# Seven pairs of places for the weights of chunks with features on rows, and forty idle products in place of five, in a three-layer kernel

## The diff under test

The first part replaces the one shift of the chunks of layout "feat" with a pair, one shift for the high and one for the low weights, taken in turn from a list of seven by the chunk's number among the feat chunks. The second part replaces the five idle products of "mix_rows" with forty of five shapes (eight each): 128 or 32 stationary columns, and 512, 384 or 256 moving columns, in the rounded type and on `x_lo` and `x_hi`. The idle product in `mix_turn` stays.

```diff
--- before.py
+++ after.py
@@ -124,7 +124,7 @@
         self.by_tokens = False
         self.room = 2 * self.size if order == "beside" else self.size
         self.off = 0
-        self.shift = 0
+        self.shift = (0, 0)
         self.home = None
         self.full = nk == 4
         self.ahead_of = None
@@ -668,8 +668,10 @@
             if p.home is None:
                 p.home = p.n % 2
 
+        shifts = ((80, 112), (112, 80), (112, 112), (80, 96), (112, 96), (80, 0), (112, 0))
+        feat = [c for c in chunks if c.layout == "feat"]
         for p in pieces:
-            p.shift = 80 if p.chunk.layout == "feat" else 0
+            p.shift = shifts[feat.index(p.chunk) % len(shifts)] if p.chunk.layout == "feat" else (0, 0)
 
         def room_of(p):
 
@@ -679,30 +681,30 @@
                 return b_hi[:, :], b_lo[:, :]
             return w_hi[:, p.home, :], w_lo[:, p.home, :]
 
-        def place(p, e):
+        def place(p, e, low):
 
             if p.home in (0, 1):
-                return p.off + e + (p.off + e) // HALF * SLACK + p.shift
+                return p.off + e + (p.off + e) // HALF * SLACK + p.shift[low]
             return p.off + e
 
         def weights_of(p):
 
-            def tiles(b):
-                return [b[:, place(p, k * p.cols):place(p, k * p.cols) + p.cols] for k in range(p.nk)]
-            return [tiles(b) for b in room_of(p)]
+            def tiles(low, b):
+                return [b[:, place(p, k * p.cols, low):place(p, k * p.cols, low) + p.cols] for k in range(p.nk)]
+            return [tiles(low, b) for low, b in enumerate(room_of(p))]
 
         def split_views(p, k0, k1):
 
 
 
             r = raw[:, p.slot, k0 * p.raw // p.nk:k1 * p.raw // p.nk]
-            at = place(p, k0 * p.cols)
-            parts = [b[:, at:at + (k1 - k0) * p.cols] for b in room_of(p)]
+            ats = [place(p, k0 * p.cols, low) for low in range(2)]
+            parts = [b[:, at:at + (k1 - k0) * p.cols] for at, b in zip(ats, room_of(p))]
             if p.order == "pairs":
                 return [(r.rearrange("p (k f t) -> p k t f", t=2, f=P),
                          *[v.rearrange("p (k t f) -> p k t f", t=2, f=P) for v in parts])]
             if p.order == "beside":
-                both = room_of(p)[0][:, at:at + 2 * p.size].rearrange("p (k c n) -> p k c n", k=p.nk, c=2)
+                both = room_of(p)[0][:, ats[0]:ats[0] + 2 * p.size].rearrange("p (k c n) -> p k c n", k=p.nk, c=2)
                 return [(r.rearrange("p (k n) -> p k n", k=p.nk), both[:, :, 0, :], both[:, :, 1, :])]
             if p.order == "twice":
                 r = r.rearrange("p (k s) -> p k s", k=p.nk)
@@ -1140,7 +1142,7 @@
                         for x in (hi, lo):
                             for j in range(4):
                                 k = 4 * h + j
-                                ins = pe.matmul(acc[32 * j:32 * j + 32, c.pair, 0, ts], w_hi[:, p.home, place(p, 0) + 32 * k:place(p, 0) + 32 * k + 32].bitcast(F32), x[:, k, ts].bitcast(F32),
+                                ins = pe.matmul(acc[32 * j:32 * j + 32, c.pair, 0, ts], w_hi[:, p.home, place(p, 0, 0) + 32 * k:place(p, 0, 0) + 32 * k + 32].bitcast(F32), x[:, k, ts].bitcast(F32),
                                                 start=(h == 0 and x is hi), stop=(h > 0 and x is lo), skip_group_check=True)
                 else:
                     wh, wl = weights_of(p)
@@ -1250,7 +1252,10 @@
                 elif kind == "rows_of":
                     rows_of(*i)
                 elif kind == "mix_rows":
-                    keep_busy(aux[:, 3, :], BUSY_MIX[0])
+                    for m, n, at in ((P, 512, 0), (32, 512, 0), (P, 512, 32), (32, 256, 0), (P, 384, 0)):
+                        for _ in range(8):
+                            ins = pe.matmul(aux[0:m, 3, 0:n], x_lo[:, 7, 0:m], x_hi[:, 0:4, :].rearrange("p k s -> p (k s)")[:, at:at + n], start=True, stop=True)
+                    own(ins)
                 elif kind == "mix_turn":
                     mix_turn(i)
                 elif kind == "ret_scores":
```

## The program it belongs to

```python
def first_block(x, positions, w_in_even, ..., ln_g, ln_b):
    for i in range(DEPTH):
        if i % 2 == 0:
            y = retention_mla_layer(x, positions, w_in_even[j], ..., w_out_even[j])
        else:
            y = moba_layer(x, positions, w_in_odd[j], w_out_odd[j])
        x = layer_norm(DN_ALPHA * x + y, ln_g[i], ln_b[i])
    return x

def second_block(x, norm_mix_w, w_in, ..., w_out, norm_mlp_w, w_ff1, w_ff2, norm_final_w):
    hn = rmsnorm(h, norm_mix_w[i])
    proj = hn @ w_in[i]
    ...
    h = h + jnp.concatenate([att, ssd], axis=-1) @ w_out[i]
    hn = rmsnorm(h, norm_mlp_w[i])
    h = h + jnp.square(jax.nn.relu(hn @ w_ff1[i])) @ w_ff2[i]
    return rmsnorm(h, norm_final_w)
```

## The kernel as it stood

| | |
|---|---|
| time, median of 3 (lowest to highest) | 793.71 us (793.69 to 795.07) |
| the profiled execution, its own time | 793.94 us |
| its span in the trace | 792.1 us |
| TensorE (PE) busy | 777.1 us, 98% |
| VectorE (DVE), ScalarE (ACT), GpSimd (POOL) busy | 513.4, 414.8, 95.5 us |
| mean granted TensorE clock | 0.996 |
| share of PE in the chain that ended last | 89% |
| feat products on x: L1077, L1078, L1079 | 840 each, mean 283, 280, 280 ns |
| tok products on x and cat: L1069, L1070, L1071 | 464, 464, 464, about 381 to 401 ns |

### Profiler output for the unedited kernel

How to read it: one execution, slowest core, us unless ns; L and a number is a source line. 1 busy time by engine, 2 the same in 40 slices (tenths; PEclk the granted TensorE clock), 3 DMA queues, 4 the chain that set the end, 5 groups by cost and what they waited for, 6 DMA issues and landing times.

```text
span 792.1 us, 13096 instructions
## 1 busy us (share of the span) xinstructions
PE 777.1 (98%) x5084; PEld 684.2 (86%) x5084; DVE 513.4 (65%) x816; ACT 414.8 (52%) x623; POOL 95.5 (12%) x69
## 2 busy tenths in 40 slices
PE   8999999999999999999999899999999999999997
PEld 7998877799988887999787799899777999999996
DVE  6975656666664668468866774886856755555554
ACT  5535445454664553445764667466655544444443
POOL 2331000000100013111300217500000000000002
PEclk9999999999999999999999999999999999999999
DMA  9855643344764644676732464553317565656541
GB/s 332 323 191 183 212 160 109 117 161 114 225 203 158 212 158 132 220 230 193 239 97 75 153 213 142 178 151 117 106 54 219 187 226 194 196 180 207 165 156 53
DMA packets 77051, 137.43 MB, mean 173 GB/s; under 512 B 7104, under 2 KB 15552, under 8 KB 76992
## 3 DMA queue, kind: packets, MB, share of 16 engines
q1 hardware_dynamic: 75744, 132.15, 51.2%
q0 software_dynamic: 1248, 4.46, 1.7%
HBM read 132.80 MB, written 1.05 MB: 169 GB/s over the span
## 4 chain that ended last, share of the span: by engine, by line
PE 89%; DVE 5%; issue 3%; POOL 2%; ACT 1%; DMA 1%; POOLq 0%; ACTq 0%; SPq 0%; DVEq 0%
PE acc L1069 13%; PE acc L1071 13%; PE acc L1070 13%; PE acc L1077 12%; PE acc L1079 12%; PE acc L1078 12%; DVE w_lo L798 2%; PE acc L1357 1%; PE acc L1391 1%; PE acc L1341 1%; PE acc L1330 1%; PE acc L1270 1%; PE acc L1226 1%; DMA raw<-in_w_in_even 1%; PE acc L1452 1%
## 5 line engine op out<-in xcount | busy, mean ns | idle before, releaser
L798 DVE TENSOR_TENSOR w_lo<-raw,w_hi 128x1024 fp32r<-128x1024 f32 (+1 forms) x224 | 274.4, 1241 | 175.0 <-ACT w_hi L778 90.9
L1077 PE MATMUL acc<-x_hi,w_hi 128*128 128x256 f32 x840 | 237.8, 283 | 1.5 <-DVE w_lo L798 1.1
L1079 PE MATMUL acc<-x_hi,w_lo 128*128 128x256 f32 x840 | 235.1, 280 | 0.0
L1078 PE MATMUL acc<-x_lo,w_hi 128*128 128x256 f32 x840 | 235.1, 280 | 0.0
L778 ACT ACTIVATE w_hi<-raw 128x1024 fp32r<-128x1024 f32 (+1 forms) x128 | 133.3, 1043 | 131.3 <-PE acc L1079 68.1
L768 ACT ACTIVATE w_hi<-raw 128x1024 fp32r<-128x1024 f32 x109 | 116.0, 1064 | 113.2 <-PE acc L1079 59.6
L1077 PEld LDWEIGHTS acc<-x_hi,w_hi 128*128 128x128 f32 x840 | 158.1, 188 | 4.9 <-issue 3.1
L1078 PEld LDWEIGHTS acc<-x_lo,w_hi 128*128 128x128 f32 x840 | 159.4, 190 | 0.8 <-issue 0.5
L1079 PEld LDWEIGHTS acc<-x_hi,w_lo 128*128 128x128 f32 x840 | 158.3, 188 | 0.0
L1069 PE MATMUL acc<-w_hi,cat_hi 128*128 128x512 f32 x272 | 109.0, 401 | 0.2 <-DVE w_lo L798 0.2
L1071 PE MATMUL acc<-w_hi,cat_lo 128*128 128x512 f32 x272 | 106.2, 391 | 0.0
(11 more groups left out here) (297 smaller groups left out, 912.3 us busy)
## 6 DMA issues: line engine op xcount, KB each, us to landing
raw<-in_w_ff SPq DMA_DIRECT2D x32, 1024.0 KB, 5.2
raw<-in_w_in_even SPq DMA_DIRECT2D x28, 1024.0 KB, 4.9
raw<-in_w_in_odd SPq DMA_DIRECT2D x16, 1024.0 KB, 5.5
raw<-in_w_in SPq DMA_DIRECT2D x16, 1024.0 KB, 5.5
raw<-in_w_out_even SPq DMA_DIRECT2D x12, 1024.0 KB, 5.2
raw<-in_w_out SPq DMA_DIRECT2D x4, 1024.0 KB, 5.2
raw<-in_w_in_even SPq DMA_DIRECT2D x4, 512.0 KB, 6.2
raw<-in_w_ukv_even SPq DMA_DIRECT2D x8, 256.0 KB, 3.2
```

The costliest lines, as they stand in the source:

```text
L798: ins = eng.tensor_tensor(lo, r, hi.bitcast(F32), ALU.subtract)
L1077: pe.matmul(o, wh[k][:, fs], hi[:, ka, :], start=start and f % 2 == 0, stop=False, skip_group_check=True)
L1078: pe.matmul(o, wh[k][:, fs], lo[:, ka, :], start=False, stop=False, skip_group_check=True)
L1079: ins = pe.matmul(o, wl[k][:, fs], hi[:, ka, :], start=False, stop=stop, skip_group_check=True)
```

## Forecast, written ahead of the run

The prediction took TensorE to bound the kernel nearly everywhere, busy for 98% of the span. It summed +5.0 (idle products) - 0.4 (clock) - 0.4 (places) = +4.2 us to 797.9 us, between 793.6 and 803.5.

## Measured

New time over old: 1.0031, so close to no change.

The changed kernel takes 796.45 us (795.44 to 796.82), against 793.68 us (792.55 to 795.80) for the kernel before on the same chip: a ratio of 1.0031, 95% interval 1.0023 to 1.0040, so 0.3% slower. That is 2.8 us by the medians, and between 1.8 and 3.2 us by the interval. The forecast was 797.9 us.

What follows compares the result with a forecast made beforehand.

Steps and rivals of the forecast that it cites:

- The idle products delay the transposes by 5.0 us: In "mix_rows": forty idle products take 7.8 us against 2.32, so the transposes start at 446.6 instead of 441.58.
- Everything behind hangs on the transposes: Behind the transposes of "mix_rows": everything depends on them, so their 5.0 us delay counts in full, +5.0 us.
- The clock gives 0.4 us back: Around 445 us: more products spare some of the lower clock's cost of about 1.6 us; idle time stays; 0.4 back.
- The places give 0.4 us back on average: Feat products: new places for the weights gain 0 to 1 us on average, counted as -0.4 us.
- The cap of 12 us: Feat products: some 2,500, mostly at the slow level, times 5 ns are the most that new places could give back.
- The strongest way to the other side: More than half of the slow feat products turn short, giving 6 to 7 us, near 791.5 us; faster had chance 0.10.
- Something like the place decides: Feat products: place of weights against activations seems to decide between 276 and 281 ns, seen under one same shift.

## Afterwards

### Why the prediction was right, and where its terms were off

The main cause of the outcome: forty idle products take 7.8 us in place of 2.3 on TensorE, which sets the end, and 3.7 us of the difference reach the end; the seven pairs of places give 1.3 us back through the distance between the products whose weights are stationary. With the idle products alone the kernel took 797.07 us (ratio 1.0044), with the places alone 792.36 us (0.9984), both against 793.8 us, and the two ratios together make the measured 0.3%. The forecast of +4.2 us was right in direction and in the path; three of its terms were off, two of them by about 1 us, and these two in the same direction.

**The idle products delay the transposes by 5.0 us: right.** The sum by shape, three of 512 columns at 0.23 us, one of 384 at 0.17 and one of 256 at 0.116, eight times each, gave 7.8 us. The trace has 0.225 to 0.238, 0.174 and 0.113, and 7.83 us in all. Thirty-two stationary columns in place of 128 made a product no shorter. The transposes came 5.02 us later, counted from the first idle product.

**Everything behind hangs on the transposes: wrong by 1.1 us.** The step took the wait of 0.48 us ahead of the transposes as the only slack. But the next thing TensorE waits for, the low parts of the new rows, needs both the transposes and VectorE, and before the change VectorE was the later: it centred the second half of the rows until 443.81 us and started on the low parts at 443.85. So the low parts started 2.27 us behind the first transpose before, and 1.16 us behind it after. The first product on the new rows was 3.91 us later, not 5.0. A delay on one branch costs only what exceeds the slack at the place where the branches join, and that was to be read from VectorE's timeline, not from TensorE's wait ahead of the transposes.

**The clock gives 0.4 us back: near in size, but not for the reason given.** The prediction held that the idle time behind the transposes stays, so that most of the cost of the lower clock stays too. In fact that wait shrank from 1.76 to 0.88 us and the clock stayed at its upper level throughout; that only 0.2 us came back is due to the next waits, so the nearness of the number is luck. In the profiled execution before, the clock was at its lower level for 3.4 us in this stretch, and some fifteen products took 0.21 us each in place of 0.12, which looks like 1.4 us. With three idle products added in the wait behind the transposes the clock stayed up, and the stretch became only 0.46 us shorter: TensorE reached its next wait, for the low parts of the next rows, earlier, and waited 0.69 us there. With forty idle products the stretch from the first product on the new rows to the third layer is 0.2 us shorter than before. And the drop is not in every execution: 7 of 23 of the kernel before have a mean granted clock of 0.999 or more, which leaves no room for it.

**The places give 0.4 us back on average: right way, too small.** They gave 1.3 us, by the kernel with the places alone as by the traces: the time of the feat products above the short distance of 113.3 ns fell from 8.5 to 7.2 us. The cap of 12 us behind this term, 2,500 products times the 5 ns between the two durations, was too high: 1,953 products took over 278 ns before, and the starts are only 4.5 ns closer at the short level, which makes the 8.5 us. The prediction said that pairs might push good products to the slow level as well as the reverse, and both happened. Chunks at 281 ns before went to 276 with the pairs (80, 112) and (112, 80); chunks at 276 before, two of the five on the ranks of the latent attention among them, went to 281 with (80, 96) and (80, 0). So the mean over seven pairs says little of any one of them: with (80, 112) for all feat chunks the kernel took 786.46 us, 7.4 us less than before. The strongest way to the other side that the prediction named, most of the slow products turning short, exists; this mixture of pairs does not take it.

**"Something like the place decides": half of it.** (80, 112) is short nearly everywhere. But with a shift of 80 for both parts the same three chunks of the first layer stood at 281 ns in one run and at 276 in another, with nothing changed up to there. Behind the idle products, on the other hand, no level changed though they shifted everything by 3.7 us, and behind the first four chunks 56 of 57 stretches kept their level over three traces with 80 and 80. So the level mostly repeats at the same point of the program; what chooses it where a place allows both stays open.

The sum as it came out: 5.0 - 1.1 - 0.2 - 1.3 = 2.4 us, against 2.8 by the medians, where 4.2 had been forecast. The 0.4 us between 2.4 and 2.8 lie inside the interval of the measurement, 1.8 to 3.2 us.

### What to carry to other kernels

Price extra work on the busiest engine by what it runs and by the slack at the next join: follow the delayed result to the instruction that consumes it, and see on every engine that feeds it who was ready last. Where a clock drop slows some products, look at what the next wait is before counting its cost as gain, and see by the granted clock of several executions whether the drop is always there. When one group of equal instructions shows two durations, try its operands' places one setting at a time over the whole kernel: a mixture of settings in one run shows in the trace which is best, but its time shows only their mean.

### What the runs showed of the hardware

- The distance between products with stationary weights (128 x 128 weights, 256 moving columns, float32 rounded) depends on where the weights lie within their buffers: 113.3 ns with high and low weights shifted by 80 and 112 columns, mostly 117.8 ns with 80 and 80, 117.8 with 80 and 0, at the full clock. Going from 80 and 80 to 80 and 112 takes about 7.6 us off the sum of these distances over some 2,600 products, and 7.4 us off the kernel.
- The Trainium skill's page "SBUF — State Buffer" lists for PE, under "Who interferes with whom", two read ports, one for the moving operand and one for weight loads, and calls them independent. That row gives no reason for an effect of the weights' place; the runs show one of 4% (4.5 of 113.3 ns), and do not show by what path it comes.
- With 80 and 80 the distance has two levels. Where each stands mostly repeats from trace to trace (56 of 57 stretches behind the first four chunks), but can differ between executions (44.35 and 45.82 us for the same first four chunks).
- In the profiled execution of the kernel before, the granted clock stood at its lower level for 3.4 us, from about 445 us, behind waits of TensorE of 0.48 and 1.76 us. With the same two waits it did not fall in the profiled execution of the kernel with one pair of places (2.54 of 5 us busy in the windows from 440 us, against 2.76), and by their mean granted clock of 0.999 or more it did not fall for that long in 7 of 23 executions of the kernel before.
- A rounded product of 512 moving columns was no shorter with 32 stationary columns than with 128: 229 to 235 against 225 to 238 ns from start to start.
